# Decay exponents of neighbouring chunks on two halves of the partitions, and the samples' norm root in PSUM

## The chip, the cores and the metric

One program runs on the 8 NeuronCores of a Trainium2 chip, two dies of four cores each. Core c computes prompt c (2048 tokens) and 16 of the 128 sample sequences (4 tokens each, 64 rows). There is no exchange between cores. The time is that of the slowest core, in microseconds (us). Engines are named as in the profile: PE (TensorE) with PEld for its weight loads, DVE (VectorE), ACT (ScalarE), POOL (GpSimd), SP (the queue that issues most DMAs).

## The reference, cut to what matters

One layer: adaLN and RMSNorm, an input projection, a convolution branch, a Mamba-2 branch with 8 groups of 4 heads, and a gated merge. The change lies in the Mamba-2 branch:

```python
cum = jnp.cumsum(dtc * a, axis=2)                    # in each chunk of 128 tokens
seg = cum[:, :, :, None] - cum[:, :, None]
decay = jnp.exp(jnp.where(mask, seg, -jnp.inf))      # the decay exponents
cb = jnp.einsum('bcqgn,bckgn->bcqkg', cc, bc)
y_intra = jnp.einsum('bcqkgr,bckgrp->bcqgrp', cb[..., None] * decay, xdt)
...                                                  # states of chunks, y_inter, y + D * xs
y = y.reshape(bsz, L, SSM_DIM) * jax.nn.silu(z)
y = rmsnorm(y.reshape(bsz, L, SSM_GROUPS, SSM_DIM // SSM_GROUPS), 1.0).reshape(bsz, L, SSM_DIM) * ssm_norm_g
```

## The kernel before

It has three stages: hidden state, convolution branch and prologue (to about 430 us), the state-space scan (to about 1150 us), and the merge with the output projection. The scan is written by hand as five instruction streams, one for each engine, with semaphores between them; each engine runs its stream strictly in the order of the code.

The scan's loop goes over units n = 0 to 31: group g = n // 4, and 512 tokens of it, b = n % 4. A unit is cut into eight slots, s = 0 to 7, and has four chunks c of 128 tokens. In unit n PE does three kinds of work:

- for unit n+1 the items of `PP_SLOTS`: four projections `p` (L649, eight matmuls of 128x512 each), four short convolutions `c` (L645), two gate projections `z` (L649). They write two PSUM banks in turn, so that an item waits (`pp_free`) until the item two before it, or the transposed outputs `pyt` (L709) or the squares' sums `pms` (L715) that share the banks, are read. In s1 the projection of `("p", 3)` waits so for `rstd` (L1012), and in s3 that of `("p", 1)` for `yg` (L1372).
- for unit n the chunks. `seg(n, c)` (L682) makes the decay exponents of chunk c and four heads: one matmul of 46 rows x 128 x 512 into PSUM bank 5 or 6. ACT takes their exponential in place (`decay`, L988), DVE multiplies with `cbm` into `MT` (L1347), and `back(n, c)` (L691, L694, L699) uses it. `seg` of chunk c waits for `MT` of chunk c-2, which frees the bank.
- for the samples the steps of `STEP_AT`, all in PSUM bank 2, each waiting (`step_free`) until the one before has been read out. `("ms", 0)` in b=3, s0 sums squares; ACT takes logarithm and exponential of them into `rs_s` (L1045, L1047), and DVE multiplies in `ynorm_s` (L1446). `("S", i)` (L764) are state products over 64 rows, read by DVE at L1430; the first one after `ms` is ("S", 4) in b=3, s2.

The 46 rows of `LH` and `RH`: 12 rows hold the cumulated sums of the chunk's tokens in three bf16 parts for four heads, 3 rows the same for all heads side by side, 31 rows a constant mask. `load_rows(u)` brings the first 15 from DRAM. Unit u uses partitions 0 to 45 when u is even and 64 to 109 when u is odd, for all its four chunks, and the loads of unit u+2 wait for the last `seg` of unit u.

POOL does in this stage the decayed state `Hd` (L1634), the product with the gate (L1745), scaled old states (L1653), masked B rows (L1645), in b=3, s0 the convolution's diagonal weights of the next group (`taps4`, L1615), and it issues the weight fetches.

Of the kernel before, what the change touches and what calls it, by code (L numbers as in the profile page):

```python
# [6 lines left out]
F32 = mybir.dt.float32  # L7
BF16 = mybir.dt.bfloat16
AF = mybir.ActivationFunctionType
# [43 lines left out]
def v3(ap, a):  # L53
    return ap.rearrange("p (a b) -> p a b", a=a)
# [26 lines left out]
def build_pass(known):  # L81
# [153 lines left out]
    pb = [x0]  # L235
# [33 lines left out]
    yk = sb("yk", [64, 256], BF16, pb)  # L269
    yg_s = sb("yg_s", [128, 2, 64], F32, pb)  # L270
    sq_s = sb("sq_s", [128, 2, 64], BF16, pb)
    rs_s = sb("rs_s", [128, 64], F32, pb)
    dtaB = sb("dtaB", [64, 2, 128], F32, pb)
    cdc = sb("cdc", [128, 32], F32, pb)
    HT = [sb("HT%d" % i, [128, 256], F32, pb) for i in range(2)]
# [35 lines left out]
    xs_in_ = tally("xs_in", 16)  # L311
    xo_in, y_out = ring("xo_in", 4), ring("y_out", 4)

    def rows46(u):


        return slice(64 * (u % 2), 64 * (u % 2) + 46)


    SRC = {"wg": w_wg, "c1": w_c1, "c2": w_c2}  # L320
# [92 lines left out]
    def step_free(g, k, i):  # L413

        n = STEPS.index((k, i))
        if n == 0 and g == 0:
            return dve_done, ("vt", 33)
        g, (k, i) = (g, STEPS[n - 1]) if n else (g - 1, STEPS[-1])
        return {"f": (act_done, ("zs_s", g)), "c": (act_done, ("xact_s", g)), "x": (dve_done, ("Bt_s", g)), "b2": (dve_done, ("MT_s", g)),
                "b1": (dve_done, ("cb_s", g)), "y1": (dve_done, ("yacc", g)), "Y": (dve_done, ("ya", g, i)), "S": (dve_done, ("S", g, i)),  # L420
                "yt": (dve_done, ("t1_s", g)), "ms": (act_done, ("rsl", g))}[k]

    def bch(t, u, c, width):
        g, s = divmod(u, 4)
# [10 lines left out]
    with nc.Block() as block:  # L435

        @block.tensor
        def _(e):
# [236 lines left out]
            def seg(u, c):  # L675
                n = 4 * u + c
                if n >= 2:
                    e.wait_ge(*dve_done["MT", n - 2])
                if c == 0:
                    e.wait_ge(*row_in[u % 2][u])  # L680
                r = rows46(u)
                e.matmul(ps[5 + c % 2], lhsT=LH[r, 128 * c:128 * c + 128], rhs=RH[r, 512 * c:512 * c + 512], start=True, stop=True).then_inc(  # L682
                    *pe_done.up("seg", n))

            def back(u, c):
# [106 lines left out]
            for n in range(-1, 33):  # L792
                for s in range(8):
                    if 0 <= n < 32 and s == 0:
                        seg(n, 0)
                        seg(n, 1)
                    if 0 <= n < 32 and s in (2, 3):
                        seg(n, s)
                    if n + 1 < 32:
                        for k, j in PP_SLOTS[s]:  # L800
                            item(k, n + 1, j)
                    if 0 <= n < 32 and s % 2 == 1:
                        back(n, s // 2)
                    if s == 1 and n >= 1:
                        epi(n - 1, 0)
                    if s == 7 and n >= 1:
                        epi(n - 1, 1)
                    if n + 1 < 32 and s == 5:
                        btok(n + 1)
                    if n + 1 < 32 and s == 6:  # L810
                        cb(n + 1)
                    if n + 1 < 32 and s == 7:
                        xtok(n + 1)
                    if 0 <= n < 32 and (n % 4, s) in STEP_AT:
                        step(n // 4, *STEP_AT[n % 4, s])
                    for m, half in LAST.get((n, s), ()):
                        merge(m, half)
# [32 lines left out]
        def _(e):  # L850
# [166 lines left out]
            def step(g, k, i):  # L1017
# [22 lines left out]
                    e.activation(out=ps[2][0:64, 0:256], in_=ps[2][0:64, 0:256], func=AF.Exp).then_inc(*act_done.up("E_s", g))  # L1040
                elif k == "ms":
                    e.wait_ge(*pe_done["ms", "s", g, 0])
                    if g:
                        e.wait_ge(*dve_done["yn_s", g - 1])
                    e.activation(out=rs_s, in_=ps[2][:, 0:64], func=AF.Ln, bias=epsb, scale=1.0 / 256.0).then_inc(*act_done.up("rsl", g))  # L1045
                    e.wait_ge(*act_done["rsl", g])
                    e.activation(out=rs_s, in_=rs_s, func=AF.Exp, scale=-0.5).then_inc(*act_done.up("rs_s", g))  # L1047

            def squares_s(g):
                e.wait_ge(*dve_done["yg_s", g])  # L1050
# [84 lines left out]
        def _(e):  # L1135
# [306 lines left out]
            def ynorm_s(g):  # L1442
                e.wait_ge(*act_done["rs_s", g])
                for j in range(2):
                    col = PC_NG + 2 * g + j
                    ins = e.scalar_tensor_tensor(out=yn_s[:, 2 * g + j, :], in0=yg_s[:, j, :], scalar=prm[:, col:col + 1], in1=rs_s,  # L1446
                                                 op0=ALU.mult, op1=ALU.mult)
                ins.then_inc(*dve_done.up("yn_s", g))

# [11 lines left out]
            for n in range(-1, 33):  # L1461
                for s in range(8):
# [22 lines left out]
                                            in1=bcall(dtv, n + 1, 64), op=ALU.mult).then_inc(*dve_done.up("xdt", n + 1))  # L1485
                    if 0 <= n < 32 and (n % 4, s) in STEP_AT:
                        step(n // 4, *STEP_AT[n % 4, s])
                    if 0 <= n < 32 and (n % 4, s) == (3, 2):
                        ynorm_s(n // 4)
                    if (n, s) == (32, 1):  # L1490
                        gated_out(0)
# [286 lines left out]
        def _(e):  # L1778
# [99 lines left out]
            def load_rows(u):  # L1878
                if u >= 2:
                    e.wait_ge(*pe_done["seg", 4 * (u - 2) + 3])  # L1880
                a = 64 * (u % 2)
                for p in range(3):
                    e.dma_start(out=v3(LH[a + 4 * p:a + 4 * p + 4, :], 4), in_=cumd[p, u].rearrange("(c h) q -> h c q", c=4)).then_inc(
                        *row_in[u % 2].up(u))
                e.dma_start(out=RH[a + 12:a + 15, :], in_=cumd[:, u].rearrange("p r q -> p (r q)")).then_inc(*row_in[u % 2].up(u))

            e.wait_ge(*dve_done["vt", 33])
            e.wait_ge(*pool_done["rows"])
# [186 lines left out]
```

## Time and profile before

| | |
|---|---|
| median of 3 runs | 1512.85 us (1510.84 to 1514.83) |
| profiled execution | 1511.81 us |
| its span, slowest core (core 6) | 1509.7 us |
| spans of the eight cores | 1497.0 to 1509.7 us |
| dies, median span and clock | 1505.6 us, 0.962; 1504.7 us, 0.962 |
| busy share of PE, DVE, ACT, POOL | 89%, 51%, 50%, 38% |
| chain that ended last | PE 68%, DVE 7%, DMA 6%, issue 6%, POOL 6%, ACT 5% |

The page's picture of the span in 40 slices, each digit a tenth of busy time:

```profile
PE   5486889885889999999999999999998999999997
...
DVE  1251586867225756667575676857666112111133
ACT  1242552645646667667676767767665111111143
POOL 1010340500045555465564556556463001222255
PEclk9798999897899999999999999999999999999999
```

Slices 12 to 30 are the scan. In a timeline row a matmul's start is reliable and its end is modelled, so that durations of PE overlap; what a matmul costs is read from the start of one to the start of the next. Instructions of one line that stand together are merged into one row with their count.

### The profile page before, as it was taken

The page shows a single profiled execution, that of the slowest core. Times are in us where ns is not written, and L with a number is a line of the kernel's source. Part 1 is how long each engine was busy: PE and PEld are TensorE (multiplying, and loading weights), DVE is VectorE, ACT ScalarE, POOL GpSimd, SP SyncE. Part 2 cuts the span into 40 slices and gives each one's busy share as a digit, 9 for nine tenths or more (in the row PEclk, how much of TensorE's full clock was granted, in tenths as well). Part 3 has the DMA queues.
Part 4 walks back from the last instruction along what each step waited for, and adds up shares of the span by engine and source line. Part 5 has one row for each costly group of instructions (what it writes and reads, how often), then busy time and mean ns, then how long its engine had stood idle before and what let it go on. Part 6 is the DMA issues. An engine that isn't in the chain of part 4 may idle for free.

```text
span 1509.7 us, 29156 instructions; the slowest of 8 cores (1497.0 to 1509.7 us)
## 1 busy us (share of the span) xinstructions
PE 1348.7 (89%) x8604; PEld 666.9 (44%) x8604; DVE 775.6 (51%) x1511; ACT 750.8 (50%) x1476; POOL 571.9 (38%) x605
## 2 busy tenths in 40 slices
PE   5486889885889999999999999999998999999997
PEld 2243444543544444444444444444443444444443
DVE  1251586867225756667575676857666112111133
ACT  1242552645646667667676767767665111111143
POOL 1010340500045555465564556556463001222255
PEclk9798999897899999999999999999999999999999
DMA  9929646232321524526153262513324823223146
GB/s 281 252 30 138 132 74 157 45 57 42 112 49 30 126 62 96 125 52 159 28 119 90 71 149 52 140 42 91 93 58 102 259 43 98 43 52 68 22 160 245
DMA packets 125519, 152.64 MB, mean 101 GB/s; under 512 B 29374, under 2 KB 105406, under 8 KB 121242
## 3 DMA queue, kind: packets, MB, share of 16 engines
q1 hardware_dynamic: 112410, 104.70, 23.1%
q0 software_dynamic: 12960, 46.08, 18.7%
q8 instruction: 78, 1.28, 0.4%
q14 instruction: 71, 0.58, 0.1%
HBM read 155.76 MB, written 43.95 MB: 132 GB/s over the span
## 4 chain that ended last, share of the span: by engine, by line
PE 68%; DVE 7%; DMA 6%; issue 6%; POOL 6%; ACT 5%; SPq 1%; DVEq 0%; ACTq 0%; POOLq 0%
PE ps L649 17%; PE ps L786 11%; PE ps L789 7%; PE ps L645 5%; PE ps L502 5%; PE ps L844 4%; PE ps L570 3%; DMA xt<-xp 3%; DMA ud<-ust 2%; PE ps L682 2%; POOL Dg L1615 1%; PE ps L752 1%; PE ps L457 1%; POOL yg L1745 1%; DVE bst L1219 1%
## 5 line engine op out<-in xcount | busy, mean ns | idle before, releaser
L649 PE MATMUL ps<-hT,rb 128*128 128x512 bf16 x1536 | 365.6, 381 | 26.1 <-ACT xact L978 15.9
L649 PEld LDWEIGHTS ps<-hT,rb 128*128 128x128 bf16 x1536 | 136.4, 98 | 215.1 <-issue 78.4
L1060 ACT ACTIVATE sgc<-ps 128x512 f32<-128x512 f32 (+1 forms) x80 | 40.8, 522 | 234.3 <-PE ps L789 231.3
L502 PE MATMUL ps<-wv,hT 128*128 128x512 bf16 (+1 forms) x544 | 126.3, 393 | 13.5 <-DVE ust L1190 13.5
L645 PE MATMUL ps<-xpad,Dg 128*128 128x512 bf16 x512 | 122.7, 382 | 6.1 <-POOL xpad L1623 4.5
L1634 POOL TENSOR_TENSOR Hd<-HT,dt_all 128x256 f32<-128x256 f32 x128 | 87.8, 686 | 100.9 <-DVE HT L1359 100.6
L1740 POOL TENSOR_TENSOR xdtd<-xdt,dt_all 128x1024 bf16<-128x1024 bf16 x32 | 60.9, 1902 | 169.9 <-DVE xdt L1484 169.9
L1355 DVE TENSOR_TENSOR ytmp<-ps,dt_all 128x256 f32<-128x256 f32 x128 | 54.0, 422 | 134.0 <-PE ps L699 132.4
L786 PE MATMUL ps<-yn,rc 128*128 128x512 bf16 x512 | 115.7, 379 | 0.0
L1347 DVE SCALAR_TENSOR_TENSOR MT<-ps,cbm 128x512 bf16<-128x512 f32 x128 | 87.7, 686 | 53.1 <-ACT ps L988 46.4
L973 ACT ACTIVATE xpad<-ps 128x512 bf16<-128x512 f32 x128 | 76.3, 596 | 62.0 <-PE ps L649 50.0
L1454 DVE TENSOR_TENSOR sgc<-ps,sgc 128x512 f32<-128x512 f32 (+1 forms) x40 | 23.2, 597 | 147.0 <-ACT sgc L1060 147.0
L978 ACT ACTIVATE xact<-ps,KF 128x512 bf16<-128x512 f32 x128 | 83.6, 687 | 18.0 <-PE ps L645 8.8
L1760 POOL TENSOR_TENSOR merged<-merged,sgc 128x512 bf16<-128x512 bf16 (+1 forms) x40 | 40.0, 1010 | 130.2 <-DVE sgc L1454 130.2
L502 PEld LDWEIGHTS ps<-wv,hT 128*128 128x128 bf16 (+1 forms) x544 | 54.2, 101 | 79.5 <-issue 23.3
L1745 POOL TENSOR_TENSOR yg<-yg,zs 128x1024 f32<-128x1024 f32 x32 | 68.0, 2125 | 31.3 <-DVE yg L1372 31.3
L988 ACT ACTIVATE ps<-ps 128x512 f32<-128x512 f32 x128 | 74.0, 579 | 11.4 <-PE ps L682 10.7
L983 ACT ACTIVATE zs<-ps 128x512 bf16<-128x512 f32 x64 | 38.2, 597 | 80.7 <-PE ps L649 78.8
L786 PEld LDWEIGHTS ps<-yn,rc 128*128 128x128 bf16 x512 | 49.7, 98 | 58.5
L1567 POOL COPY U<-U 128x656 bf16<-128x656 bf16 x32 | 43.3, 1377 | 78.3 <-PE ps L570 36.1
L645 PEld LDWEIGHTS ps<-xpad,Dg 128*128 128x128 bf16 x512 | 45.0, 97 | 62.9 <-issue 17.8
L1065 ACT ACT_TABLE_LOAD x55 | 70.6, 1283 | 1.0
(259 smaller groups left out, 2587.8 us busy)
## 6 DMA issues: line engine op xcount, KB each, us to landing
h0f<-st_h SPq DMA_DIRECT2D x64, 256.0 KB, 4.5
o_hs<-h0f SPq DMA_DIRECT2D x64, 256.0 KB, 2.8
wa<-w_ada SPq DMA_DIRECT2D x12, 1024.0 KB, 15.8
rb<-w_wg POOLq DMA_DIRECT2D x8, 1536.0 KB, 11.4
xt<-xp SPq DMA_DIRECT2D x16, 512.0 KB, 20.5
h0T<-st_hT POOLq DMA_DIRECT2D x32, 256.0 KB, 4.7
ynd<-ynst SPq DMA_DIRECT2D x32, 256.0 KB, 2.2
yn<-ynd SPq DMA_DIRECT2D x4, 2048.0 KB, 21.3
```

The lines of the kernel that those rows point to most:

```text
L502: ins = e.matmul(ps[2 * (n % 2) + j][0:np_, :], lhsT=hT[:, kc, a:a + np_], rhs=w[:, j, kc, :], start=(kc == 0), stop=(kc == 7))
L645: ins = e.matmul(bank, lhsT=Dg[:, j, tap, :], rhs=xpad[u % 2][:, j, tap:tap + 512], start=(tap == 0), stop=(tap == 3))
L649: ins = e.matmul(bank, lhsT=w[:, kc, c0_:c0_ + 128], rhs=hT[:, kc, blk(s)], start=(kc == 0), stop=(kc == 7))
L786: e.matmul(bank, lhsT=w[:, cc, :], rhs=rhs, start=(cc == 0), stop=(cc == nk - 1))
L789: ins = e.matmul(bank, lhsT=w[:, nk + kc, :], rhs=hT[:, kc, blk(k)], start=(kc == 0), stop=(kc == 7))
L973: e.activation(out=xpad[u % 2][:, j, 3:515], in_=bank, func=AF.Copy).then_inc(*act_done.up("ev", "p", u, j))
L978: e.activation(out=xact[u % 2][:, j, :], in_=bank, func=AF.Silu, bias=prm[:, col:col + 1]).then_inc(*act_done.up("ev", "c", u, j))
L988: e.activation(out=ps[5 + c % 2], in_=ps[5 + c % 2], func=AF.Exp).then_inc(*act_done.up("E", n))
L1065: e.activation(out=wrm[:, j:j + 1], in_=epsb, func=AF.Exp if j else AF.Silu).then_inc(*act_done.up("wrm", n, j))
L1347: e.scalar_tensor_tensor(out=MT[c % 2], in0=v3(ps[5 + c % 2], 4), scalar=1.0, in1=cbm[:, c:c + 1, :].broadcast_to([128, 4, 128]), op0=ALU. ...
L1634: e.tensor_tensor(out=hq(Hd), in0=hq(HT[u // 4 % 2]), in1=bch(cdv, u, c, 64), op=ALU.mult).then_inc(*pool_done.up("Hd", n))
L1745: e.tensor_tensor(out=yg[(n - 1) % 2], in0=yg[(n - 1) % 2], in1=zs[(n - 1) % 2], op=ALU.mult).then_inc(*pool_done.up("yg", n - 1))
```

## The change

The exponents of chunks 0 and 2 of every unit use partitions 0 to 45, those of chunks 1 and 3 partitions 64 to 109; the unit's parity picks the columns. `seg(n, 3)` moves from slot s3 to s2, behind `seg(n, 2)`. The row loads bring half as much in each of twice as many DMAs. The logarithm and exponential of the samples' squares stay in PSUM bank 2; `ynorm_s` reads them there and moves from b=3, s2 to s1 on DVE, and the step after `ms` waits for `ynorm_s` instead of for the logarithm. The tensor `rs_s` is gone, and the tensors behind it lie 256 bytes lower in each partition.

```diff
-    rs_s = sb("rs_s", [128, 64], F32, pb)
...
-    def rows46(u):
-        return slice(64 * (u % 2), 64 * (u % 2) + 46)
+    def rows46(c):
+        return slice(64 * (c % 2), 64 * (c % 2) + 46)
...
-                "yt": (dve_done, ("t1_s", g)), "ms": (act_done, ("rsl", g))}[k]
+                "yt": (dve_done, ("t1_s", g)), "ms": (dve_done, ("yn_s", g))}[k]
...
-                r = rows46(u)
-                e.matmul(ps[5 + c % 2], lhsT=LH[r, 128 * c:128 * c + 128], rhs=RH[r, 512 * c:512 * c + 512], start=True, stop=True).then_inc(
+                r, a = rows46(c), 2 * (u % 2) + c // 2
+                e.matmul(ps[5 + c % 2], lhsT=LH[r, 128 * a:128 * a + 128], rhs=RH[r, 512 * a:512 * a + 512], start=True, stop=True).then_inc(
                     *pe_done.up("seg", n))
...
-                    if 0 <= n < 32 and s in (2, 3):
-                        seg(n, s)
+                    if 0 <= n < 32 and s == 2:
+                        seg(n, 2)
+                        seg(n, 3)
...
-                    if g:
-                        e.wait_ge(*dve_done["yn_s", g - 1])
-                    e.activation(out=rs_s, in_=ps[2][:, 0:64], func=AF.Ln, bias=epsb, scale=1.0 / 256.0).then_inc(*act_done.up("rsl", g))
+                    e.activation(out=ps[2][:, 0:64], in_=ps[2][:, 0:64], func=AF.Ln, bias=epsb, scale=1.0 / 256.0).then_inc(*act_done.up("rsl", g))
                     e.wait_ge(*act_done["rsl", g])
-                    e.activation(out=rs_s, in_=rs_s, func=AF.Exp, scale=-0.5).then_inc(*act_done.up("rs_s", g))
+                    e.activation(out=ps[2][:, 0:64], in_=ps[2][:, 0:64], func=AF.Exp, scale=-0.5).then_inc(*act_done.up("rs_s", g))
...
-                    ins = e.scalar_tensor_tensor(out=yn_s[:, 2 * g + j, :], in0=yg_s[:, j, :], scalar=prm[:, col:col + 1], in1=rs_s,
+                    ins = e.scalar_tensor_tensor(out=yn_s[:, 2 * g + j, :], in0=yg_s[:, j, :], scalar=prm[:, col:col + 1], in1=ps[2][:, 0:64],
...
-                    if 0 <= n < 32 and (n % 4, s) == (3, 2):
+                    if 0 <= n < 32 and (n % 4, s) == (3, 1):
                         ynorm_s(n // 4)
...
-                a = 64 * (u % 2)
-                for p in range(3):
-                    e.dma_start(out=v3(LH[a + 4 * p:a + 4 * p + 4, :], 4), in_=cumd[p, u].rearrange("(c h) q -> h c q", c=4)).then_inc(
-                        *row_in[u % 2].up(u))
-                e.dma_start(out=RH[a + 12:a + 15, :], in_=cumd[:, u].rearrange("p r q -> p (r q)")).then_inc(*row_in[u % 2].up(u))
+                w = u % 2
+                for odd in range(2):
+                    a = 64 * odd
+                    for p in range(3):
+                        e.dma_start(out=v3(LH[a + 4 * p:a + 4 * p + 4, 256 * w:256 * w + 256], 2),
+                                    in_=cumd[p, u].rearrange("(k o h) q -> o h k q", k=2, o=2)[odd]).then_inc(*row_in[w].up(u))
+                    e.dma_start(out=v3(RH[a + 12:a + 15, 1024 * w:1024 * w + 1024], 2),
+                                in_=cumd[:, u].rearrange("p (k o h) q -> o p k (h q)", k=2, o=2)[odd]).then_inc(*row_in[w].up(u))
```

On PE, a unit with b=2, slots s2 and s3, between the transposes of the outputs (L709) and `back` of chunk 1 (L691); L752 is a sample product ("Y", 2). Before:

```order
L709 MATMUL ps<-KB,ytok_140 128x128 x8
L682 MATMUL ps<-RH,LH 128x512
L649 MATMUL ps<-hT,rb_197 128x512 x8
L752 MATMUL ps<-h0T_175,Cm 64x256 x4
L682 MATMUL ps<-RH,LH 128x512
L649 MATMUL ps<-hT,rb_197 128x512 x8
L691 MATMUL ps<-xdt_128,MT_137 128x64 x4
```

and now, with every line number one less:

```order
L708 MATMUL ps<-KB,ytok_140 128x128 x8
L681 MATMUL ps<-RH,LH 128x512 x2
L648 MATMUL ps<-hT,rb_196 128x512 x8
L751 MATMUL ps<-h0T_174,Cm 64x256 x4
L648 MATMUL ps<-hT,rb_196 128x512 x8
L690 MATMUL ps<-xdt_128,MT_137 128x64 x4
```

The two exponent matmuls (L682, now L681) stand together, and no exponent stands between the projections of s2 and s3. Units with b=0 differ from this only in having no sample product there.

On PE, a unit with b=3, the same slots, where L764 is the sample's state product ("S", 4). Before:

```order
L709 MATMUL ps<-KB,ytok_139 128x128 x8
L682 MATMUL ps<-RH,LH 128x512
L649 MATMUL ps<-hT,rb_196 128x512 x8
L764 MATMUL ps<-Bm,xdtd_s 128x512
L682 MATMUL ps<-RH,LH 128x512
L649 MATMUL ps<-hT,rb_196 128x512 x8
L691 MATMUL ps<-xdt_129,MT_137 128x64 x4
```

and now:

```order
L708 MATMUL ps<-KB,ytok_139 128x128 x8
L681 MATMUL ps<-RH,LH 128x512 x2
L648 MATMUL ps<-hT,rb_195 128x512 x8
L763 MATMUL ps<-Bm,xdtd_s 128x512
L648 MATMUL ps<-hT,rb_195 128x512 x8
L690 MATMUL ps<-xdt_129,MT_137 128x64 x4
```

The state product (L764, now L763) has lost the exponent that stood behind it.

On DVE, b=3, slots s1 to s3, where h0f is the old sample state and yg the output with its skip term. Before:

```order
L1372 SCALAR_TENSOR_TENSOR yg_144<-xact_123,KF,ps 128x512 x2
L1347 SCALAR_TENSOR_TENSOR MT_136<-ps,cbm 128x512
L1430 TENSOR_TENSOR h0f_173<-h0f_173,ps 128x512
L1446 SCALAR_TENSOR_TENSOR yn_s<-yg_s,KF,rs_s 128x64 x2
L1355 TENSOR_TENSOR ytmp<-ps,dt_all 128x256
```

and now:

```order
L1370 SCALAR_TENSOR_TENSOR yg_144<-xact_123,KF,ps 128x512 x2
L1444 SCALAR_TENSOR_TENSOR yn_s<-yg_s,KF,ps 128x64 x2
L1345 SCALAR_TENSOR_TENSOR MT_136<-ps,cbm 128x512
L1428 TENSOR_TENSOR h0f_172<-h0f_172,ps 128x512
L1353 TENSOR_TENSOR ytmp<-ps,dt_all 128x256
```

The pair that writes `yn_s` has moved ahead of `MT` and of the state sum, and reads PSUM in place of `rs_s`.

## Rows read from the trace of the kernel before

**Rows 1.** Stretches: length; busy us of PE, PEld, DVE, ACT, POOL; clock, DMA, GB/s
```profile
430.00:1150.00 720.00, 676.69 (x4589) 331.05 (x4587) 477.68 (x891) 494.42 (x971) 402.12 (x437) 0.99 0.37 88
```

**Rows 2.** Waits of PE, 430 to 1150 us: us in total, times, longest
```profile
PE ps L649 <- DVE yg L1372: 5.1, 7, 1.2
```

**Rows 3.** Timeline, unit b=0 (n=12): start us, us, instruction [idle before]
```profile
708.26 0.60 PE L682 MATMUL ps<-RH,LH 46*128 46x512 bf16 x2
...
708.80 1.90 PE L649 MATMUL ps<-hT,rb 128*128 128x512 bf16 x8
...
710.11 0.66 ACT L1012 ACTIVATE rstd<-ps,epsb 128x512 f32<-128x512 f32 x1
...
710.91 1.89 PE L649 MATMUL ps<-hT,rb 128*128 128x512 bf16 x8 [0.22 <-ACT rstd L1012]
...
712.22 0.69 DVE L1347 SCALAR_TENSOR_TENSOR MT<-ps,cbm 128x512 bf16<-128x512 f32 x1 [1.12 <-ACT ps L988]
...
712.64 0.28 PE L691 MATMUL ps<-xdt,MT 128*128 128x64 bf16 x4
...
713.51 0.39 PE L682 MATMUL ps<-RH,LH 46*128 46x512 bf16 x1
...
713.83 1.90 PE L649 MATMUL ps<-hT,rb 128*128 128x512 bf16 x8
...
715.66 0.39 PE L682 MATMUL ps<-RH,LH 46*128 46x512 bf16 x1
```

**Rows 4.** Timeline, unit b=2 (n=18)
```profile
851.27 0.62 PE L752 MATMUL ps<-h0T,Cm 128*64 128x256 bf16 x4
...
852.15 1.90 PE L649 MATMUL ps<-hT,rb 128*128 128x512 bf16 x8
...
856.49 0.61 PE L752 MATMUL ps<-h0T,Cm 128*64 128x256 bf16 x4
...
857.07 1.89 PE L649 MATMUL ps<-hT,rb 128*128 128x512 bf16 x8
...
862.38 1.90 PE L649 MATMUL ps<-hT,rb 128*128 128x512 bf16 x8
```

**Rows 5.** Timeline, unit b=1 (n=17)
```profile
830.64 1.89 PE L649 MATMUL ps<-hT,rb 128*128 128x512 bf16 x8 [0.65 <-DVE yg L1372]
```

**Rows 6.** Timeline, from the end of b=2 (n=18) to b=3 (n=19)
```profile
862.98 0.46 DVE L1436 SCALAR_TENSOR_TENSOR yg_s<-xact_s,KF,ps 128x64 f32<-128x64 bf16 x2
...
872.89 0.68 DVE L1347 SCALAR_TENSOR_TENSOR MT<-ps,cbm 128x512 bf16<-128x512 f32 x1
...
873.04 0.39 PE L764 MATMUL ps<-Bm,xdtd_s 64*128 64x512 bf16 x1
...
873.04 0.39 PE L682 MATMUL ps<-RH,LH 46*128 46x512 bf16 x1
...
873.36 1.90 PE L649 MATMUL ps<-hT,rb 128*128 128x512 bf16 x8
...
874.20 4.98 DVE L1446 SCALAR_TENSOR_TENSOR yn_s<-yg_s,KF,rs_s 128x64 bf16<-128x64 f32 x2
...
876.88 2.03 POOL L1653 TENSOR_TENSOR h0f<-h0f,cdc 128x512 f32<-128x512 f32 x2
...
878.25 1.89 PE L649 MATMUL ps<-hT,rb 128*128 128x512 bf16 x8 [0.50 <-ACT xact L978]
...
885.10 1.90 PE L649 MATMUL ps<-hT,rb 128*128 128x512 bf16 x8
```

**Rows 7.** Single lines: count, duration ns min/median/max, first and last start, forms
```profile
L1446 DVE SCALAR_TENSOR_TENSOR yn_s<-yg_s,KF,rs_s x16: 271/1185/4792, 514.0 to 1144.8; 128x64 bf16<-128x64 f32 x16
...
L1384 DVE SCALAR_TENSOR_TENSOR ynst<-yg,KF,rstd x64: 733/746/1764, 496.4 to 1167.7; 128x512 bf16<-128x512 f32 x64
...
L1347 DVE SCALAR_TENSOR_TENSOR MT<-ps,cbm x128: 673/688/693, 442.4 to 1147.4; 128x512 bf16<-128x512 f32 x128
...
L1883 SPq DMA_DIRECT2D LH<-cumd x96: 257/298/1340, 427.8 to 1120.5; - x96
```

## The prediction

> **What bounds the kernel now.** I began with the view of all cores: both dies stand at the same clock and within 1 us, the slowest core spans 1509.7 us, its execution took 1511.81 us. Then the page: PE is busy for 89% of the span, and the chain that ended last is PE for 68%. The change touches only the middle stage, the state-space scan from about 430 to 1150 us, so I read a table of stretches for it: PE is busy for 677 of 720 us there, at a granted clock of 0.99 (the 2.4 GHz level), the other engines for 402 to 494 [rows 1]. So PE is the bound, with some 43 us of holes. The list of waits names who leaves them, such as 5.1 us in 7 waits for DVE's `yg` [rows 2], and the timeline shows where in a unit each stands. A unit is one group's 512 tokens, 8 slots s0 to s7, 22.5 us long; four units b = 0 to 3 make a group, 8 groups the stage. I write S4 for the sample step ("S", 4).
>
> The reader is to see two things. First, in s0 of a b=0 unit [rows 3] PE starts the projection of slot s1 at 710.91, and its row says that it waited 0.22 us for ACT's `rstd` at L1012, which ended at 710.11+0.66 = 710.77. Every unit looked at has this 0.14 us hand-over there, b=1 to b=3 too. That start is thus set by ACT's own queue and not by the PE work ahead of it. Second, in b=3 [rows 6] DVE starts the pair that writes `yn_s` (L1446) at 874.20 and holds it for 4.98 us, until 879.18, although the shortest of the form takes 0.27 us [rows 7]. It is let go when POOL's run of instructions ends, at 876.88+2.03 = 878.91. Of the 16, one in each of the first seven groups is as long (the longest 4.79) [rows 7]. Behind it on DVE stand the unit's `back` and the sums that PE waits for.
>
> **Exponent matmuls on two halves.** Each L682 is 46 rows by 512 columns. What one costs is read from starts: from its start to the next projection's is 713.83-713.51 = 0.32 us, and PE arrives at it late: eight projection matmuls take 712.64-710.91 = 1.73 us when `back` follows, but 715.66-713.83 = 1.83 when an exponent follows, so 0.10 is lost going in [rows 3]. A single costs 0.42. A pair on one half costs 708.80-708.26 = 0.54 plus 0.10 = 0.64 [rows 3]. What a pair on two halves costs is shown too: in b=3 the sample's S4 (rows 0 to 63) and an exponent (rows 64 to 109) both start at 873.04, and the next projection starts at 873.36, 0.32 later, as after a single [rows 6]. So a pair on two halves is 0.44, with 0.02 for the second start.
>
> In s0, 32 pairs go from 0.64 to 0.44. I count this as nothing: the start at 710.91 is ACT's, and PE's wait there grows from 0.22 to 0.42. If that cover were gone it would be 32 x 0.20 = 6.4 us.
>
> In s2 and s3 it depends on b:
> - b=0: two singles, 0.84, become one pair, 0.44: 0.40 each [rows 3].
> - b=1: the projection that follows the second exponent waits 0.65 us for DVE's `yg` (L1372), the bank of the transposed outputs [rows 5]. Removing 0.42 ahead of it only lengthens that wait: 0.
> - b=2: the sample product Y2 with the exponent behind it takes 852.15-851.27 = 0.88 us to the next projection; the same product Y3 without one takes 857.07-856.49 = 0.58 [rows 4]. The move saves 0.30, less 0.02: 0.28.
> - b=3: the second exponent ran beside S4's rows and cost nothing, as shown; leaving it costs 0.02. Nothing is gained.
> Sum: 8 x 0.40 + 8 x 0.28 = 5.4 us.
>
> The moved exponent must now wait for MT of chunk 1 in s2 instead of s3. It is written at 712.22+0.69 = 712.91 and PE comes to s2 at 713.51 [rows 3]; with the 0.14 hand-over 0.46 us are left, and both ends hang on the same ACT queue. Its own semaphore and its exponential behind it on ACT keep their place in the queue. I take 0, and at worst the 0.46 is overrun by a few tenths.
>
> The Trainium skill (TensorE: Matmul & The Clock Gate, "The cost: per-tile semaphore tail") says that when each of the concurrent matmuls signals on its own, the signals queue at about 26 ns each. By it the 16 gained pairs would cost 0.4 us more. The overlapping pair of rows 6, which signals twice, is followed after the same 0.32 us as a single, so I leave it out.
>
> **Row loads.** SP issues 8 small transfers for a unit in place of 4, all in s3. Each holds SP for 0.3 us (L1883) [rows 7], so 1.2 us more. They stand behind the sample-state loads of s1 in SP's queue, SP spends hundreds of microseconds waiting in this stage, and the rows are wanted only in s0 of the next unit. I take 0.
>
> **The root in PSUM.** On ACT two small instructions write PSUM instead of SBUF: 0. On DVE the pair reads one SBUF tensor and one PSUM tensor. The MT instruction has the same kinds of operands: 128 of them lie between 673 and 693 ns although POOL is busy for 402 of the 720 us, while the forms with both tensors in SBUF reach 1764 (L1384) and 4792 ns (L1446) [rows 1, 7]. So the block goes, and the pair takes 0.46 us, as the like pair of L1436 with a PSUM input does [rows 6].
> What that gives on PE: in b=3 from the first `z` projection to the second is 885.10-878.25 = 6.85 us; in b=2, with nearly the same work between, 862.38-857.07 = 5.31 [rows 4, 6]. b=3 has a sample state product in place of two short transposes, 0.12 more, so 1.42 us are to be had. I take 1.3, since DVE's `ynorm` of the unit before (L1384, both tensors in SBUF) now comes 4 us earlier, into POOL's busy run, and is held in its turn.
>
> What it costs: the bank of the sample chain is now free only when `yn_s` is done, and S4 is the next to use it. DVE comes to the pair at 872.89, where MT stands now, and ends it at 873.35; with 0.14 hand-over S4 starts at 873.49 instead of 873.04 [rows 6]: 0.45 later, with all of PE queued behind. Between the ends 0 and 0.6 I take 0.45. With 0.02 from above, b=3 gains 1.3-0.47 = 0.83 us, 7 times (the last group's b=3 has no next unit; there S4 waits longer and a 1.9 us wait of S5 shrinks, 0 in sum, at most 1 either way): 5.8 us.
>
> The Trainium skill (SBUF — State Buffer, "Who interferes with whom") has a DVE instruction with two SBUF inputs and a GpSimd one that reads SBUF exclude each other, the later being blocked while the first runs. That the two conflict agrees with the row, but the row shows the block lasting through more than one POOL instruction. If `ynorm` were held by only one, the 1.3 would be the full 1.42 and the sum 0.8 us larger.
>
> **Sum.** 5.4+5.8 = 11.2 us: 1511.81-11.2 = 1500.6 for the profiled execution, and as that one lies 1.0 under the median of 1512.85, 1501.6 us.
>
> **Rivals.**
> - The block moves: `ynorm` in b=3 is held for as long as `yn_s` was (4.5 us). Then z to z stays near 6.5, b=3 loses 0.12 instead of gaining, and 5.4-0.8 = 4.6 us are left: 1508.2. For it: POOL still has the same work there. Against: the longest of 64 is 1.76 us [rows 7].
> - ACT's start moves too, since the end of the unit before comes earlier relative to it, and the s0 pairs count: 6.4 more, 1495.2. Against: the same hand-over in every unit.
> - Exponents on two halves do not overlap: a pair stays 0.64, b=0 gives 0.20, b=2 0.08, so 2.2+5.8 = 8.0: 1504.8. Against: the 873.04 rows.
> - Slower: the pair `yn_s`, now ahead of S4, is still held by POOL. In b=3 POOL runs without a break until 878.91, so S4 would start near 879.2 instead of 873.04: 6.1 us in 7 units, less 5.4 elsewhere, 1550. It decides as soon as the hold exceeds 0.8+0.45 us. Against: the 128 undisturbed MT rows.
> - The edits do nothing for the path, because PE's waits take up all: 1511 to 1513.
>
> **Chances.** Forecast 0.64; block moves 0.13; s0 counts 0.08; no overlap 0.05; nothing 0.05; slower, with a late MT counted in, 0.05. About 0.3%, 4.5 us, is what a measurement tells from no change. Faster by more than that (under 1508.3): forecast, s0, no overlap and half of the moved block, 0.83; within it 0.12; slower 0.05. The range, 1494 to 1510, takes in the two nearer rivals; the bounds of the unknown costs (S4 0 to 0.6, `ynorm` 0 to the full 1.42, MT a few tenths) fill it.
>
> **What would show it.** Exponent pairs with starts some 0.02 us apart and 0.32 us to the next projection; the projection of s1 still released by `rstd`, with a wait 0.2 us longer; b=1's wait on `yg` near 1.0 us; `yn_s` at 0.27 us in all 16; S4 in b=3 waiting about 0.4 us for DVE; z to z in b=3 near 5.5 us; units of b=0 shorter by 0.4 us, of b=1 by nothing, of b=2 by 0.3 and of b=3 by 0.8. A `yn_s` over 1 us, an exponent that waits for MT, or pairs 0.2 us apart would make it wrong.

## The result and the profile after

Over 11 runs beside 11 of the kernel before, the changed kernel takes 1501.64 us in the median (1499.99 to 1510.39) against 1512.44. The ratio is 0.9935, 95% interval 0.9924 to 0.9947: faster by 0.65%. Forecast were 1501.6 us. That the number fits hides that two of its terms were off in opposite directions. All ratios here compare undisturbed runs alone, and in the profiles of the last four experiments two to four cores, with a granted clock of 0.942 to 0.949 over the span where the others had 0.955 or more, are left out of the lengths, since their scan is some 5 us longer.

The profiled execution took 1501.09 us, against 1511.81, and its slowest core (core 7) spans 1499.2 us, the eight 1484.6 to 1499.2. Dies: 1491.9 us at clock 0.963, 1495.8 us at 0.961. In the chain that ended last PE still has 68%; GpSimd's share fell from 6% to 2%, and ACT's rose from 5% to 9%.

The row of the scan that answers to [rows 1], the waits of PE in it that answer to [rows 2], and the single lines that answer to [rows 7]:

```profile
430.00:1150.00 720.00, 671.72 (x4639) 332.79 (x4640) 461.19 (x902) 497.31 (x978) 407.12 (x441) 0.99 0.38 90
...
PE ps L648 <- ACT rstd L1012: 10.7, 29, 0.6
PE ps L648 <- DVE yg L1370: 5.9, 7, 1.5
PE ps L763 <- DVE yn_s L1444: 5.3, 6, 2.3
...
L681 PE MATMUL ps<-RH,LH x128: 372/386/603, 440.5 to 1128.7; 46*128 46x512 bf16 x128
...
L1444 DVE SCALAR_TENSOR_TENSOR yn_s<-yg_s,KF,ps x16: 276/276/279, 512.7 to 1131.0; 128x64 bf16<-128x64 f32 x16
```

The same two views of the kernel before, with the rows that [rows 2] and [rows 7] did not show:

```profile
PE ps L649 <- ACT rstd L1012: 4.3, 15, 0.4
PE ps L764 <- POOL Bm L1645: 3.3, 7, 0.5
...
PE ps L764 <- POOL HT L1639: 2.3, 7, 0.4
PE ps L691 <- DVE ytok L1363: 2.2, 8, 0.6
...
L682 PE MATMUL ps<-RH,LH x128: 372/386/387, 439.6 to 1140.3; 46*128 46x512 bf16 x128
```

Read together they tell the story in short. The `rstd` wait grew from 4.3 to 10.7 us, about 0.2 us a unit: that is the s0 saving, turned into waiting. `yn_s` no longer exceeds 279 ns. Three waits of PE that ran through GpSimd and `ytok`, 7.8 us, are gone, and one of 5.3 us for `yn_s` has come. From the first to the last of the 128 exponents it is 1140.3-439.6 = 700.7 us before and 1128.7-440.5 = 688.2 after, on the slowest cores.

That length is the clean measure, since the cores' spans scatter by 15 us with what lies ahead of the scan; in one profile it agrees on all eight cores to 0.6 us. It has one flaw: the last exponent itself moved a slot ahead. So I use beside it the way from the first exponent of unit 0 to the first of unit 31, in the median of the cores 695.2 us before and 683.2 after: 12.0 us shorter. On the slowest cores themselves it is 12.5 us shorter, and the profiled execution only 10.7, since the core of after enters the scan 0.9 us later and takes 1.1 us more from the start of unit 31 to its end (375.5 against 374.4). Over the eight cores that last stretch scatters from 373 to 377 us in both kernels.

By unit, median over all cores and the groups 1 to 6 of the time from a unit's first `back` matmul to the next unit's:

| | b=0 | b=1 | b=2 | b=3 |
|---|---|---|---|---|
| before | 23.15 | 22.47 | 21.80 | 22.47 |
| after | 22.89 | 22.47 | 21.48 | 21.45 |
| gain | 0.26 | 0 | 0.32 | 1.02 |
| forecast | 0.40 | 0 | 0.28 | 0.83 |

Unit 0 is a case of its own. It has no unit ahead of it whose `rstd` or `yg` PE would wait for, and it is 0.63 us shorter (21.43 to 20.80): the 0.20 of a pair in s0 and the 0.40 of the moved exponent, the prediction's own prices where nothing covers them. With it the units give 0.63 + 7 x 0.26 + 8 x 0.32 + 7 x 1.02 = 12.2 us by these medians, where 12.0 were measured and 11.2 forecast.

The timeline of a b=0 unit (n=12), which answers to [rows 3]; then of the s2 and s3 of the next b=0 unit (n=16); then the wait of n=17 that answers to [rows 5]:

```profile
704.18 0.39 PE L681 MATMUL ps<-RH,LH 46*128 46x512 bf16 x2
704.50 1.90 PE L648 MATMUL ps<-hT,rb 128*128 128x512 bf16 x8
706.84 1.89 PE L648 MATMUL ps<-hT,rb 128*128 128x512 bf16 x8 [0.43 <-ACT rstd L1012]
...
798.01 0.39 PE L681 MATMUL ps<-RH,LH 46*128 46x512 bf16 x2
798.33 3.80 PE L648 MATMUL ps<-hT,rb 128*128 128x512 bf16 x16
798.70 1.40 DVE L1370 SCALAR_TENSOR_TENSOR yg<-xact,KF,ps 128x512 f32<-128x512 bf16 x2
801.97 0.28 PE L690 MATMUL ps<-xdt,MT 128*128 128x64 bf16 x4
...
824.88 1.89 PE L648 MATMUL ps<-hT,rb 128*128 128x512 bf16 x8 [0.74 <-DVE yg L1370]
```

The two exponents of s0 now run side by side, 4 ns apart: the next projection starts 704.50-704.18 = 0.32 us after it where it took 0.54, and the projection behind, 706.84-704.18 = 2.66 us after the pair, stands where it stood before (710.91-708.26 = 2.65 [rows 3]). In n=16 the projection of s3 began 1.73 us ahead of `back` at 801.97 (eight matmuls, as in [rows 3]), at 800.24: 0.14 behind the end of the `yg` pair at 798.70+1.40 = 800.10. That is a hand-over, though PE's row shows no gap.

The timeline of the b=3 unit n=19, which answers to [rows 6], with GpSimd's `Bm` in it:

```profile
859.36 0.39 PE L681 MATMUL ps<-RH,LH 46*128 46x512 bf16 x2
...
861.04 1.90 POOL L1738 TENSOR_TENSOR xdtd<-xdt,dt_all 128x1024 bf16<-128x1024 bf16 x1 [4.31 <-DVE xdt L1482]
...
865.13 1.90 PE L648 MATMUL ps<-hT,rb 128*128 128x512 bf16 x8
866.81 0.47 DVE L1444 SCALAR_TENSOR_TENSOR yn_s<-yg_s,KF,ps 128x64 bf16<-128x64 f32 x2
867.64 0.37 PE L763 MATMUL ps<-Bm,xdtd_s 64*128 64x512 bf16 x1 [0.61 <-DVE yn_s L1444]
...
872.58 2.87 DVE L1382 SCALAR_TENSOR_TENSOR ynst<-yg,KF,rstd 128x512 bf16<-128x512 f32 x2
872.79 1.11 POOL L1632 TENSOR_TENSOR Hd<-HT,dt_all 128x256 f32<-128x256 f32 x1
872.83 1.89 PE L648 MATMUL ps<-hT,rb 128*128 128x512 bf16 x8 [0.50 <-ACT xact L978]
873.87 1.03 POOL L1643 TENSOR_TENSOR Bm<-Bt_s,KF 64x512 bf16<-64x512 bf16 x1
875.21 0.39 PE L763 MATMUL ps<-Bm,xdtd_s 64*128 64x512 bf16 x1
878.09 1.90 PE L648 MATMUL ps<-hT,rb 128*128 128x512 bf16 x8
```

And what the kernel before had in the same place, between the two `z` projections of [rows 6]:

```profile
865.43 0.60 PE L682 MATMUL ps<-RH,LH 46*128 46x512 bf16 x2
...
879.99 0.61 POOL L1634 TENSOR_TENSOR Hd<-HT,dt_all 128x256 f32<-128x256 f32 x1 [1.09 <-DVE HT L1359]
880.56 1.03 POOL L1645 TENSOR_TENSOR Bm<-Bt_s,KF 64x512 bf16<-64x512 bf16 x1
881.85 0.37 PE L764 MATMUL ps<-Bm,xdtd_s 64*128 64x512 bf16 x1 [0.50 <-POOL Bm L1645]
...
884.79 0.37 PE L764 MATMUL ps<-Bm,xdtd_s 64*128 64x512 bf16 x1 [0.26 <-POOL HT L1639]
```

So the held `yn_s` pair reached PE mostly by a detour: GpSimd's next `Hd` waits for DVE, `Bm` stands behind it, and S6 of the samples waits for `Bm`. S6 starts 881.85-865.43 = 16.42 us into the unit before and 875.21-859.36 = 15.85 after, 0.57 sooner. The second `z` projection starts 885.10-865.43 = 19.67 us into it before and 878.09-859.36 = 18.73 after, 0.94 sooner; the other 0.37 lies behind S6, where the kernel before shows S7's wait of 0.26.

### The profile page after: what moved, and what is told of

Its sections match the earlier page's. It is cut to its first block, busy times and chain, and to the rows that moved or that the text cites. A ratio compares the mean times of both kernels' runs of the same rounds, so it can differ in the third digit from the quotient of the medians.

```text
span 1499.2 us, 29277 instructions; the slowest of 8 cores (1484.6 to 1499.2 us)
## 1 busy us (share of the span) xinstructions
PE 1330.6 (89%) x8604; PEld 664.0 (44%) x8604; DVE 753.2 (50%) x1511; ACT 749.4 (50%) x1476; POOL 574.3 (38%) x605
## 4 chain that ended last, share of the span: by engine, by line
PE 68%; ACT 9%; issue 6%; DVE 6%; DMA 6%; POOL 2%; SPq 1%; ACTq 0%; DVEq 0%; POOLq 0%
PE ps L648 17%; PE ps L785 12%; PE ps L788 8%; PE ps L644 6%; PE ps L501 5%; PE ps L844 4%; DMA xt<-xp 3%; DMA ud<-ust 2%; PE ps L569 2%; ACT ps L988 1%; PE ps L763 1%; PE ps L751 1%; ACT rstd L1012 1%; PE ps L456 1%; DVE bst L1217 1%
## 5 line engine op out<-in xcount | busy, mean ns | idle before, releaser
L1632 POOL TENSOR_TENSOR Hd<-HT,dt_all 128x256 f32<-128x256 f32 x128 | 91.1, 711 | 87.3 <-DVE HT L1357 86.8
```

The lines of the kernel that those rows point to most:

```text
L1632: e.tensor_tensor(out=hq(Hd), in0=hq(HT[u // 4 % 2]), in1=bch(cdv, u, c, 64), op=ALU.mult).then_inc(*pool_done.up("Hd", n))
```

## The experiments

All are edits of the changed kernel. "First to last" is the start of the first to the start of the last of the 128 exponents; "0 to 31" is unit 0's first to unit 31's first; both are medians of the cores, and the units' times are as in the table above. Ratios are against the kernel before on the same chip, whose median was 1512.44, 1509.56 (the next four) and 1519.28 us (the last four).

| kernel | time | ratio, interval | first to last | 0 to 31 | b=0, 1, 2, 3 |
|---|---|---|---|---|---|
| before | 1512.44 | | 700.3 | 695.2 | 23.15, 22.47, 21.80, 22.47 |
| changed | 1501.64 | 0.9935 (0.9924 to 0.9947) | 688.2 | 683.2 | 22.89, 22.47, 21.48, 21.45 |
| e_pairs | 1504.2 | 0.9969 (0.9956 to 0.9982) | 695.2 | 690.2 | 22.89, 22.47, 21.48, 22.47 |
| e_root | 1504.36 | 0.9968 (0.9953 to 0.9982) | 696.5 | 688.5 | 23.14, 22.47, 21.79, 21.58 |
| e_same_half | 1499.57 | 0.9938 (0.9917 to 0.9959) | 690.5 | 685.5 | 22.93, 22.47, 21.69, 21.49 |
| e_early_sbuf | 1550.35 | 1.0267 (1.0247 to 1.0287) | 739.3 | 734.3 | 22.89, 22.47, 21.48, 28.73 |
| e_waits | 1511.25 | 0.9941 (0.9923 to 0.9959) | 688.9 | 683.9 | 22.89, 22.47, 21.48, 21.56 |
| e_late | 1499.6 | 0.9859 (0.9828 to 0.9889) | 680.2 | 675.2 | 22.89, 22.47, 21.48, 20.36 |
| e_ln_first | 1504.36 | 0.9890 (0.9862 to 0.9918) | 682.3 | 676.8 | 22.61, 22.43, 20.87, 21.62 |
| e_best | 1494.93 | 0.9831 (0.9813 to 0.9850) | 673.2 | 667.8 | 22.56, 22.43, 20.95, 20.30 |

**e_pairs: the exponents' part alone.** The root goes back to SBUF and `ynorm_s` to s2.

```diff
-"ms": (dve_done, ("yn_s", g))
+"ms": (act_done, ("rsl", g))
-e.activation(out=ps[2][:, 0:64], in_=ps[2][:, 0:64], func=AF.Ln, ...)
+e.activation(out=rs_s, in_=ps[2][:, 0:64], func=AF.Ln, ...)
...
-                    if 0 <= n < 32 and (n % 4, s) == (3, 1):
+                    if 0 <= n < 32 and (n % 4, s) == (3, 2):
```

> The changed kernel with the root as before (in SBUF, pair of yn_s in s2, S4 waiting for the logarithm). Theory: only the move of the second exponent counts, 0.26 us in b=0 (the projection of s3 is then released by DVE's yg), 0.32 in b=2, nothing in b=1 and b=3: first to last exponent start 695.5 to 696.5 us (before 700.7, changed 688.2), time 1507 to 1508. Rival, the pairs of s0 count as well: 0.2 x 32 more, 689, and 1501. Rival, b=0 gives its full 0.40: 694.5.

Measured: 5.0 us of the 12.0 by the way from 0 to 31. First to last it is 695.1 to 695.4 on the eight cores, a little under what was expected. Units of b=0 and b=2 have their whole gain and b=3 none. The s0 pairs are worth nothing but in unit 0, and b=0 is worth 0.26 and not 0.40 in this kernel too.

**e_root: the root's part alone.** This is the changed kernel with rows, order and loads of the exponents as before.

```diff
-                    if 0 <= n < 32 and s == 2:
-                        seg(n, 2)
-                        seg(n, 3)
+                    if 0 <= n < 32 and s in (2, 3):
+                        seg(n, s)
```

> The kernel before with the root's part alone (PSUM, pair of yn_s in s1, S4 waiting for yn_s; exponents as before). Theory: b=3 from z to z falls from 6.9 to 5.4 us, and S4 comes 0.66 later, so 0.87 us in 7 units: 6 us, first to last exponent start near 694.6, time near 1506.3. Rival, DVE's block moves to ynorm and keeps the stretch long: 700, 1512. Additive parts would give 688.2 to 689.6 together.

Measured: 6.7 us from 0 to 31, but only 3.8 by first to last, for which more was expected: in unit 31 S4 waits 2.93 us for `yn_s` (until 1134.05), and here the last exponent still stands behind S4. The two parts give 5.0 + 6.7 = 11.7 of the 12.0 us, so they add up. The z to z time in b=3 is 5.08 us against 6.81 before and 5.13 in the changed kernel (medians over seven groups).

**e_same_half: the order without the two halves.** All four chunks of a unit are on one half, by the unit's parity, and the row loads are as before; `seg(n, 3)` stays in s2.

```diff
-                r, a = rows46(c), 2 * (u % 2) + c // 2
+                r, a = rows46(u), c
```

> The changed kernel, but all chunks of a unit on one half of the partitions again, by its parity, with row loads as before; the exponents stay moved. Theory: a pair costs 0.53 in place of 0.32 us everywhere, but that shows only in b=2 (8 x 0.2 us): s0 is covered by rstd, b=0 and b=1 by DVE's yg, b=3 by the wait of S4 for yn_s. First to last 689.5 to 690.5 us, time 1503. Rival, the overlap is worth 0.21 us in each of 64 pairs: 701 us, 1515.

```profile
L681 PE MATMUL ps<-RH,LH x128: 373/377/582, 436.9 to 1127.4; 46*128 46x512 bf16 x128
```

1127.4-436.9 = 690.5. That is as theory had it. The overlap of the halves is worth only 2.3 us of the 12.0 (0 to 31: 685.5 against 683.2): 0.04 in b=0 and b=3, 0.21 in b=2, and 0.43 in unit 0, where both of its pairs count (21.23 against 20.80). The rest of the exponents' gain is that the fourth exponent stands beside the third and no longer alone. The rows of before price that too: two singles are 0.84 us, a pair on one half 0.64 [rows 3]. By time the two cannot be told apart.

**e_early_sbuf: the root in SBUF again, all else as changed.** `yn_s` is computed in s1 from `rs_s`, and S4 waits for it.

```diff
-out=yn_s[:, 2 * g + j, :], in0=yg_s[:, j, :], ..., in1=ps[2][:, 0:64]
+out=yn_s[:, 2 * g + j, :], in0=yg_s[:, j, :], ..., in1=rs_s
```

> The changed kernel with the root in SBUF (rs_s as before) and everything else as changed: pair of yn_s in s1, S4 waiting for it. Theory: a DVE instruction with both tensors in SBUF is held until POOL's run of instructions ends; at that place the run lasts about 6 us more, so S4 comes 5.8 us later in 7 units: yn_s of 6 us, time near 1542, first to last 729. Rival, it is held for the one POOL instruction under way (1.04 us at most): below 1506. Rival, PSUM is not what freed it: 1502.

The wait of PE, one held pair on DVE, what GpSimd did meanwhile, what PE did behind the wait, and a stretch as in [rows 1], in which the clock was 0.50:

```profile
PE ps L764 <- DVE yn_s L1447: 46.7, 8, 6.5
...
800.18 6.39 DVE L1447 SCALAR_TENSOR_TENSOR yn_s<-yg_s,KF,rs_s 128x64 bf16<-128x64 f32 x2
...
804.46 2.03 POOL L1654 TENSOR_TENSOR h0f<-h0f,cdc 128x512 f32<-128x512 f32 x2
...
806.93 0.58 PE L764 MATMUL ps<-Bm,xdtd_s 64*128 64x512 bf16 x1 [6.54 <-DVE yn_s L1447]
807.44 3.27 PE L649 MATMUL ps<-hT,rb 128*128 128x512 bf16 x8
...
803.40:810.20 6.80, 3.27 (x8) 1.13 (x9) 4.46 (x3) 0.00 (x0) 3.09 (x3) 0.50 0.43 90
```

It is the slower rival of the prediction made real, 2.7% slower, 46.7 us of waiting. S4 starts 13.94 us into a b=3 unit where it started 8.28 in the changed kernel, 5.7 us later (medians), as the theory had it. But the unit is 7.3 us longer (28.73 against 21.45), and so the run is 8 us over the expected time and 10 us over the expected first to last. The missing 1.6 us a unit is mostly TensorE's clock, which neither the prediction nor the expectation reckoned with: PE stands idle from about 800.4, the granted clock is at its lower level, 0.50 (1.2 GHz), from 803.4 to 810.2, and the eight projection matmuls behind S4 take 810.54-807.44 = 3.10 us to `back`, where they take 1.74 in the changed kernel (867.94 to 869.68); S4 itself takes 0.51 to the next start and not 0.30. The trace has such a stretch in each of the seven b=3 units that a next one follows, where the changed kernel has none.

The pair is let go at 800.18+6.39 = 806.57, when GpSimd's run ends at 804.46+2.03 = 806.49; since 794.67 it has worked without a break at `xdtd`, `Hd`, `Dg`, `Hd`, `yg` and the `h0f` pair. The Trainium skill (SBUF — State Buffer, "Summary: rules for kernel authors") has the second of the two blocked until the first finishes. That the two conflict agrees; here the block outlasts several GpSimd instructions. With the one operand in PSUM the same instruction takes 276 ns in the same place: PSUM alone makes the early `yn_s` possible.

**e_waits: two waits ahead of the one that comes last.** In the changed kernel's trace S4 starts 0.36 us after the `yn_s` pair ends (867.64 against 866.81+0.47), not 0.14, in every group. Three waits of PE stand in a row there. The edit moves the wait for all of S0 to S7.

```diff
-                e.wait_ge(*by[what])
+                if k != "S":
+                    e.wait_ge(*by[what])
...
                     e.wait_ge(*pool_done["Bm", g, i // 2])
                     e.wait_ge(*dve_done["xdtd_s", g])
+                    e.wait_ge(*by[what])
```

> The changed kernel, with TensorE's two waits that are already met ahead of S4 to S7 (for Bm and for xdtd_s) put ahead of the wait for yn_s and the root's copies instead of behind it. In the changed kernel's trace S4's first matmul starts 0.358 us after the yn_s pair ends, in all 8 groups, with three semaphore waits of 0.105 us in a row between them. Theory A (each of those waits takes its time in series): S4 starts 0.21 us earlier in 7 groups that have a next one, 1.5 us in all: the exponent matmuls' first to last start goes from 688.2 to about 686.7, b=3's period from 21.45 to 21.24, the time from 1501.6 to about 1500.1 us. Rival B (the 0.358 is the signal's own way, the rows of the waits only show it): 688.2, 21.45 and 1501.6 unchanged.

```profile
870.57 1.90 PE L648 MATMUL ps<-hT,rb 128*128 128x512 bf16 x8
872.25 0.46 DVE L1446 SCALAR_TENSOR_TENSOR yn_s<-yg_s,KF,ps 128x64 bf16<-128x64 f32 x2
872.86 0.37 PE L765 MATMUL ps<-Bm,xdtd_s 64*128 64x512 bf16 x1 [0.39 <-DVE yn_s L1446]
...
880.68 0.37 PE L765 MATMUL ps<-Bm,xdtd_s 64*128 64x512 bf16 x1 [0.19 <-issue]
```

S4 comes 872.86-870.57 = 2.29 us after the projection's start, where it took 867.64-865.13 = 2.51: the 0.21 of theory A to the hundredth. But the units got no shorter, 21.56 against 21.45. Both theories missed the next cover. S6 waits for `Bm`, which GpSimd ends 15.54 us into the unit in both kernels; in the changed kernel S6 starts 0.31 behind it, here 0.36, where two waits now stand behind that one and one did before, and the convolution behind it comes 0.07 later still. By time, 0.9941 against 0.9935, the two kernels are alike. The order of waits is worth its 0.1 us each only at the wait that comes last, and for S6 that is `Bm`.

**e_late: S4 to S7 later.**

```diff
-(3, 2): ("S", 4), (3, 3): ("S", 5), (3, 5): ("S", 6), (3, 6): ("S", 7)
+(3, 3): ("S", 4), (3, 4): ("S", 5), (3, 6): ("S", 6), (3, 7): ("S", 7)
```

> The changed kernel, with S4, S5, S6 and S7 one to one steps later in TensorE's order of a b=3 unit (ahead of the back pieces of (3,3), (3,4), (3,6) and (3,7) instead of (3,2), (3,3), (3,5) and (3,6)), so that S4 comes behind more of the back block's matmuls. Theory A (what is left of the block's cost on TensorE is S4's wait for yn_s, 0.66 us): up to 0.66 us less in each of 7 groups, 4.6 us in all: first to last start near 683.6 instead of 688.2, b=3's period near 20.8 instead of 21.45, the time near 1497 us. Rival B (the Bm and Hd chain of ScalarE and GpSimd that S4 to S7 hang on is later too and takes it back at S6 or S7, or at the next unit's first pieces): within 1 us of 688.2. Rival C (the step that moved makes the next projection late for ScalarE): above 689.

```profile
868.48 3.80 PE L648 MATMUL ps<-hT,rb 128*128 128x512 bf16 x16
872.54 0.39 PE L763 MATMUL ps<-Bm,xdtd_s 64*128 64x512 bf16 x1
...
883.26 0.39 PE L763 MATMUL ps<-Bm,xdtd_s 64*128 64x512 bf16 x1
883.26 0.60 PE L681 MATMUL ps<-RH,LH 46*128 46x512 bf16 x2
```

8.0 us, where theory A had 4.6 at most; a unit of b=3 is 1.1 us shorter. Three things come together: S4 waits for nothing (16 projection matmuls run through), S6 comes 1.7 us behind `Bm` and so off GpSimd's chain, and S7 starts together with the next unit's exponents, at 883.26, and costs next to nothing. The sizes of the second and third were not measured apart; an estimate from the rows is 0.66 for S4's wait, 0.1 for S6 and 0.3 for S7, as an exponent alone takes 0.32 to the next projection. By time the ratio, 0.9859, lies clear of 0.9935 even at the ends of the intervals.

**e_ln_first: the logarithm of `rstd` first on ACT.**

`epi` now has the logarithm as its part 1 and the exponential as its part 2.

```diff
                     if 0 <= n < 32:
+                        if s == 0 and n >= 2:
+                            epi(n - 2, 1)
                         if s == 0:
                             state(n, 0)
                             decay(n, 0)
-                        if s == 0 and n >= 2:
-                            epi(n - 2, 1)
                         if s == 0:
                             decay(n, 1)
+                        if s == 0 and n >= 2:
+                            epi(n - 2, 2)
```

> The changed kernel, with ScalarE's order in piece s0 altered: the Ln of rstd comes first, then HTbf and the exponentials E(0) and E(1), then the Exp of rstd, where Ln and Exp of rstd both stood behind E(0). It tests the reason why the s0 pair of exponents brought nothing: TensorE's projection of s1 waits for rstd (0.43 us at b=0, 0.28 at b=1, 0.22 at b=2, 0.57 at b=3 in the changed kernel, 10.7 us in all), and rstd waits for ScalarE's queue. Theory A: with rstd's Ln off the queue's end the projection starts 0.2 to 0.4 us earlier in each of 32 units, 6 to 12 us in all, first to last start 677 to 682. Rival B (VectorE's yg, which ends within 0.1 us of ScalarE there, is the next cover): less than 2 us, 686.5 to 688. Rival C (E(0) late, so that the chain E, MT, back is late by the Ln's 0.2 us): above 690.

```profile
863.03 1.90 PE L648 MATMUL ps<-hT,rb 128*128 128x512 bf16 x8
864.83 1.89 PE L648 MATMUL ps<-hT,rb 128*128 128x512 bf16 x8
...
878.49 0.37 PE L763 MATMUL ps<-Bm,xdtd_s 64*128 64x512 bf16 x1 [0.56 <-POOL Bm L1648]
```

6.4 us from 0 to 31, the lower end of theory A. The wait for `rstd` is gone from this unit (864.83 follows 863.03 without one) and from the list of PE's waits, where it had 10.7 us, so its cause is settled: it was ACT's order. But it does not count in every unit. b=2 gives 0.6, b=0 0.3, b=1 nothing, and b=3 is 0.17 longer; from exponent to exponent it is unchanged, 21.65 us. In this b=3 unit S6 takes the whole back, waiting 0.56 us for the same `Bm`.

**e_best: the last three together.**

> The three preceding edits together on the changed kernel (waits reordered, S4 to S7 later, the Ln of rstd first). If each gives its full size: 688.2 - 4.6 - 9 = near 675 for the first to last start of the exponents and 1488 us; with S4's wait gone the reordered waits are worth nothing more. If the covers named as rivals hold for both: 1499 to 1501 us. A sum of the parts as measured beside it tells whether they overlap.

From 0 to 31 it is 15.4 us shorter than the changed kernel, where the parts give 8.0 + 6.4 - 0.7 = 13.7. They help one another: with S6 off `Bm` the earlier `rstd` can count in b=3, which takes 20.20 us from exponent to exponent here and 20.58 in e_late. Its ratio of 0.9831 to the kernel before lies clear of the changed kernel's 0.9935. It is faster than both.

## Why the prediction was right, and where it was not

- *Exponents in s0: 0.* Right, and by the cause given, in all units but unit 0, which has no `rstd` to wait for. `rstd` releases the next projection, whose wait grew by 0.21, and e_ln_first removed that wait by ACT's order alone.
- *A pair on two halves costs 0.32 us to the next projection.* Right: 0.32 (704.18 to 704.50), the second start 4 ns behind the first and not 0.02 us. The pair signals twice, so the row speaks again for leaving out the 26 ns a signal of the Trainium skill (TensorE: Matmul & The Clock Gate, "The cost: per-tile semaphore tail"). But e_same_half shows that the overlap was the small part of the gain, 2.3 us.
- *b=0: 0.40.* Mis-sized: 0.26, but for unit 0, which has no `yg` to wait for. I treated PE's work from s2 to s3 as the path and did not look for the next cover. The trace of before had it: the `yg` pair of DVE ends 7.34 us into the unit there as here (800.10 in the unit of n=16 that begins at 792.75), so that the projection of s3 can't start ahead of 7.48. It started at 7.72 (715.66+0.32-708.26 [rows 3]); of the 0.40 only 0.24 were to be had.
- *b=1: 0, b=2: 0.28.* 0 and 0.32, right. The wait on `yg` in b=1 came out at 0.74 and not near 1.0; why is open, but the unit's length stayed.
- *MT in time, row loads 0.* PE's waits show none of an exponent for `MT` or for the rows. No run has the doubled loads alone; e_same_half, with the loads of before, leaves no gain that they would explain.
- *`yn_s` released.* Right: 276 to 279 ns in all 16. *`ynorm` held in its turn.* It was, though it comes 2.8 us earlier and not 4: 2.87 us for the pair at 872.58, where 1.41 stand in the kernel before (881.44), 1.5 us more and not the 4.5 of the rival. GpSimd pays beside it: `Hd` at 872.79 takes 1.11 us where it mostly takes 0.61, as in each of seven groups here and nowhere before, and `Bm` comes 0.5 us later by that. How much of this reached PE was not measured apart. An estimate is 0.1: S6 starts 875.21-874.89 = 0.32 us behind the start of the four small transposes ahead of it, and in e_late, with `Bm` long done, the next matmul does so after 0.22.
- *z to z in b=3: 1.3 gained of at most 1.42.* Mis-sized: 6.81 to 5.13 in the median of seven groups, 1.68. The floor that I took from b=2, 5.31+0.12, was none. What made b=3 shorter than it was not traced.
- *S4 0.45 later.* Mis-sized: 867.64-865.13 = 2.51 against 873.04-871.20 = 1.84, 0.67. DVE did start the pair where I had put it (1.68 after the projection, forecast 1.69). The missing 0.22 is the hand-over: 0.14 holds for an instruction with one wait, S4 has three in a row. e_waits showed it by taking 0.21 away. The last two misses cancel in part: 1.68-0.66 = 1.02 where 1.3-0.47 = 0.83 was forecast, 1.3 us more in seven groups, and b=0 gave 0.8 us less in eight (0.63 + 7 x 0.26 against 3.2). The scan gained 12.0 us for 11.2, and what lies outside it took some back. So the sum came out right by luck as well.
- *The slower rival, 1550.* e_early_sbuf made it real: b=3 is 28.73-22.47 = 6.3 us longer than in the kernel before, where the rival had 6.1. But it left out two things that nearly cancel: z to z falls here too, by 1.7 us (6.81 to 5.09), and the low clock costs 1.6.
- *What paced b=3.* The prediction spoke of DVE's own `back` work behind the block. The rows of before show another way, from DVE to GpSimd's `Hd` and `Bm` and from there to S6 and S7. In the changed kernel the wait of `Hd` for DVE is gone, and GpSimd works without a break from `xdtd` at 861.04 to the end of `Bm` at 873.87+1.03 = 874.90. So `Bm` ends 15.54 us into the unit there, in e_waits, in e_late and in e_ln_first alike: what these runs moved on PE and ACT does not move it. With the way known, the next step (S4 to S7 later) could have been seen from the trace.

## What to carry to other kernels

Ahead of crediting a saving on the bound engine, look for the next instruction there that anything else releases and subtract that releaser's end plus the hand-over from its start: a gap of zero in the row does not mean that there is slack behind it (b=0, S6). Where two SBUF operands of a small DVE instruction are held by GpSimd, put one into PSUM first and move the instruction forward only then; the move alone cost 3%, part of it in a lower clock behind the long wait. And waits are cheap only when met behind other work: put the one that comes last at the end, and each instruction has its own last one.

## What the runs showed of the hardware

- Waits of PE on several semaphores pass one after the other: with one wait 0.14 us from signal to start, with two met ones behind it 0.36, with these moved ahead of it 0.15 (872.86 against 872.25+0.46 in e_waits).
- TensorE's granted clock fell to 0.50 within each of the 6.5 us waits of e_early_sbuf, and eight full matmuls behind one took 3.10 us instead of 1.74. Behind the 0.6 us waits of the changed kernel it stayed at 1.0.
- Going from full matmuls to 46-row ones costs about 0.10 us [rows 3]. The Trainium skill (TensorEngine Tiling (Array Packing), "Key Properties") says that changing the tiling mode drains the engine; e_same_half fits it: without any overlap, with the fourth exponent beside the third alone, 2.7 of the 5.0 us of the exponents' part remain. That it is a drain was not tested.
- Small matmuls seem to start out of the order in which they are written. At the border from b=1 to b=2 of the changed kernel the sample product S1 and the exponents stand so:

```profile
838.12 0.39 PE L763 MATMUL ps<-Bm,xdtd_s 64*128 64x512 bf16 x1
838.12 0.60 PE L681 MATMUL ps<-RH,LH 46*128 46x512 bf16 x2
```

The first exponent starts 7 ns after S1 and the second 0.22 us later, in all eight groups. S1 uses partitions 0 to 63. In the kernel before, where both exponents of this unit are on partitions 0 to 45, the first starts 0.23 us after S1 and the second 0.22 later. So the one that starts at once should be the one on the other half, and that is chunk 1's, though chunk 0's is written first. The order is inferred from the spacing; the rows don't carry the chunk. If it is so, the first signal of the pair is not that of the exponent written first; ACT reads them only from 839.45 on, long after both have started.
- ACT's logarithm of 128x64 takes 273 ns from PSUM into PSUM where it took 299 ns into SBUF (medians of eight), and the exponential behind it 208 ns within PSUM where it took 257 within SBUF.
